# Decay to the chunk's end: eight short exponentials on ScalarE in place of two subtractions and one exponential

**Trace summary.** The page is one execution under the profiler, slowest core; times in us unless marked ns, Lnnn a source line. Parts: engine busy times, 40 slices in busy tenths (PEclk is TensorE's granted clock), DMA queues, the critical chain, the costliest instruction groups (busy, mean ns, idle before and its releaser), DMA issues.

```text
span 1741.9 us, 24708 instructions
## 1 busy us (share of the span) xinstructions
PE 1653.1 (95%) x9365; PEld 1456.4 (84%) x9365; DVE 1375.1 (79%) x1312; ACT 1086.0 (62%) x1109; POOL 126.3 (7%) x160
## 2 busy tenths in 40 slices
PE   6979799999999788999999999999999999999986
PEld 6978799999999678888888888888888888888876
DVE  5588865555647987898898998998998988988975
ACT  5453543343745335777777777777777777777765
POOL 0027400000000760000000000000000000000000
PEclk9995899999999679999999999999999999999999
DMA  9530055655464004699999999999999999999970
GB/s 321 173 122 1 1 170 194 193 181 187 140 193 151 19 1 146 234 361 348 380 352 347 371 361 344 373 360 342 368 358 352 362 359 357 360 337 380 354 275 25
DMA packets 180915, 446.43 MB, mean 256 GB/s; under 512 B 8044, under 2 KB 82424, under 8 KB 180856
## 3 DMA queue, kind: packets, MB, share of 16 engines
q1 hardware_dynamic: 180856, 445.61, 71.9%
HBM read 444.54 MB, written 1.05 MB: 256 GB/s over the span
## 4 chain that ended last, share of the span: by engine, by line
PE 60%; DVE 4%; issue 1%; ACT 1%; DVEq 0%; ACTq 0%
PE bank L540 18%; PE bank L542 18%; PE bank L541 18%; PE bank L773 2%; PE bank L783 1%; PE bank L650 1%; PE bank L637 1%; DVE X L1458 1%; DVE W L1374 1%; DVE X L1578 1%; ACT W L954 1%; DVE X L1471 0%; PE bank L803 0%; PE bank L802 0%; DVE X L1481 0%
## 5 line engine op out<-in xcount | busy, mean ns | idle before, releaser
L1374 DVE TENSOR_TENSOR W<-ring,W 128x2048 fp32r<-128x2048 f32 x421 | 963.1, 2290 | 245.7 <-ACT W L954 243.9
L954 ACT ACTIVATE W<-ring 128x2048 fp32r<-128x2048 f32 x421 | 806.4, 1918 | 338.7 <-PE bank L542 337.1
L540 PE MATMUL bank<-W,VH 128*128 128x512 f32 x896 | 351.7, 393 | 1.2 <-DVE W L1374 1.2
L542 PE MATMUL bank<-W,VL 128*128 128x512 f32 x896 | 349.1, 390 | 0.0
L541 PE MATMUL bank<-W,VH 128*128 128x512 f32 x896 | 348.7, 389 | 0.0
L540 PE MATMUL bank<-W,HH 128*128 128x512 f32 x536 | 210.9, 394 | 4.6 <-DVE HL L1789 4.6
L541 PE MATMUL bank<-W,HH 128*128 128x512 f32 x536 | 209.4, 391 | 0.0
L542 PE MATMUL bank<-W,HL 128*128 128x512 f32 x536 | 209.4, 391 | 0.0
L540 PEld LDWEIGHTS bank<-W,VH 128*128 128x128 f32 x896 | 168.2, 188 | 36.3 <-issue 2.0
L542 PEld LDWEIGHTS bank<-W,VL 128*128 128x128 f32 x896 | 168.2, 188 | 35.3
L541 PEld LDWEIGHTS bank<-W,VH 128*128 128x128 f32 x896 | 168.3, 188 | 33.8
(11 more groups left out here) (262 smaller groups left out, 2291.8 us busy)
## 6 DMA issues: line engine op xcount, KB each, us to landing
ring<-in_w_exp_gate_dram SPq DMA_DIRECT2D x112, 1024.0 KB, 5.8
ring<-in_w_exp_up_dram SPq DMA_DIRECT2D x112, 1024.0 KB, 5.3
ring<-in_w_exp_down_dram SPq DMA_DIRECT2D x112, 1024.0 KB, 5.2
ring<-in_w_in_dram SPq DMA_DIRECT2D x34, 1024.0 KB, 5.7
ring<-in_w_dense_gate_dram SPq DMA_DIRECT2D x11, 1024.0 KB, 5.2
ring<-in_w_dense_up_dram SPq DMA_DIRECT2D x11, 1024.0 KB, 5.3
ring<-in_w_dense_down_dram SPq DMA_DIRECT2D x11, 1024.0 KB, 5.0
ring<-in_w_out_dram SPq DMA_DIRECT2D x8, 1024.0 KB, 5.9
```

The source lines that it names most:

```text
L540: mm(out, left[0], right[0], start=start, stop=False, skip_group_check=True)
L542: return mm(out, left[1], right[0], start=False, stop=stop, skip_group_check=True)
L954: fn(W[:, n % SPLIT_RING, 0, :], ring[:, n % RING, :], ACT.Copy).then_inc(high_ready, 1)
L1374: tt(W[:, s, 1, :], ring[:, n % RING, :], W[:, s, 0, :].bitcast(F32), ALU.subtract).then_inc(split_ready, 1)
```

**Timings so far.**

- median of 3 runs (range): 1743.42 us (1740.79 to 1743.63)
- profiled execution, its span: 1743.69 us, 1741.9 us
- busy over the span: TensorE 95%, VectorE 79%, ScalarE 62%, GpSimd 7%
- L1471, the subtractions of plane 6: 24 instructions, median 944 ns, of 123.1 to 645.9 us
- L1073, the exponential of plane 6: 12 instructions, median 630 ns
- L1073 waits for L1471: 15.6 us in 12 waits

**Reference program.**

```python
def step(state, inp):
    q_c, k_c, v_c, g_c = inp
    b = jnp.cumsum(g_c, axis=-2)
    o_inter = jnp.einsum('bhck,bhkv->bhcv', q_c * jnp.exp(b), state)
    diff = b[:, :, :, None, :] - b[:, :, None, :, :]
    decay = jnp.exp(jnp.where(mask, diff, 0.0)) * mask_f
    scores = jnp.einsum('bhtsk,bhsk->bhts', q_c[:, :, :, None, :] * decay, k_c)
    o = o_inter + jnp.einsum('bhts,bhsv->bhtv', scores, v_c)
    b_last = b[:, :, -1:, :]
    state = (jnp.exp(b_last[:, :, 0, :])[..., None] * state
             + jnp.einsum('bhsk,bhsv->bhkv', k_c * jnp.exp(b_last - b), v_c))
    return state, o
```

**Change tried.** VectorE no longer writes plane 6. ScalarE reads the running sums itself, with scale -1 and the chunk's total as a per-partition bias, in one instruction for each chunk of 64 tokens and direction: eight of 64 elements a partition in place of one of 512. `diff_ready` counts four steps for a unit in place of five, and ScalarE has no wait ahead of plane 6.

```diff
@@ ScalarE, for each unit @@
-                        act.wait_ge(diff_ready, 5 * n + (1, 3, 4)[i])
+                        act.wait_ge(diff_ready, 4 * n + (1, 3, 4)[i])
...
-                    act.wait_ge(diff_ready, 5 * n + 5)
-                    fn(xb[:, 6, :, :], xb[:, 6, :, :], ACT.Exp).then_inc(exp_ready, 1)
+                    for turn in range(2):
+                        for c in range(T // CHUNK):
+                            d, at = (c + turn) % 2, slice(c * CHUNK, (c + 1) * CHUNK)
+                            last = fn(xb[:, 6, turn, at], G[:, d, u, at], ACT.Exp, scale=-1.0, bias=TOT[:, d, u, c:c + 1])
+                    last.then_inc(exp_ready, 1)
@@ VectorE, difference(u, part) @@
-                    if part == 3:
-                        for turn in range(2):
-                            last = tt(both_ways(xb, (6 * 2 + turn) * T, CHUNK, 0),
-                                      part_of(TOT, turn * 24 + u * 4, [[(25, -23)[turn], 2], [2, 2], [0, CHUNK]]),
-                                      by_chunk(G, u, turn), ALU.subtract)
-                        last.then_inc(diff_ready, 1)
@@ VectorE, where the parts stand @@
-                        for i in range(4):
+                        for i in range(3):
                             difference(0, i)
...
                         if u == 0:
-                            difference(1 + g // 4, g % 4)
-                        elif g < 4 and u < 4:
+                            if g % 4 < 3:
+                                difference(1 + g // 4, g % 4)
+                        elif g < 3 and u < 4:
                             difference(u + 2, g)
```

More of the change, by code:

```diff
@@ L1065, in mixer @@
                         if i == 0:
-                            act.wait_ge(diff_ready, 5 * n + 2)
+                            act.wait_ge(diff_ready, 4 * n + 2)
                             fn(xb[:, 1, :, :], xb[:, 0, :, :], ACT.Exp, scale=-1.0).then_inc(exp_ready, 1)
```

**Outcome.** New time over old: 0.9959, so close to no change.

The changed kernel takes 1735.17 us (median of 9 runs, 1733.24 to 1738.67), the kernel before, run beside it, 1743.42 us (9 runs). The ratio is 0.9959, with a 95% interval of 0.9948 to 0.9971: 8.25 us less, 0.3 to 0.5% by the interval.

A forecast was written before the change was run, and what follows sets the result against it. The prediction took the scans' chain of waits through VectorE as the bound: 16.9 us of subtractions on it, two thirds kept, ScalarE charged nothing, so 1743.4 - 11 = 1732 us, 8 in 10 between 1725 and 1739 us.

The forecast's parts named there:

- the chain of waits in the scans: Both layers' scans: the chain goes through VectorE for much of the stage; layer 1's removed subtractions stand there for 8.45 us.
- both layers as alike: Scans of layers 0 and 1: layer 1's 8.45 us on the chain, taken for two layers alike, would be 16.9 us.
- the gain kept: Both layers' scans: two thirds of the 16.9 us of subtractions on the chain comes back, about 11 us.
- a unit or two a layer: Scans: this many head units counted as bound by TensorE, where a shorter VectorE queue gives nothing.
- part of the others: Scans, remaining head units: part of them counted as caught by TensorE or GpSimd soon after; no separate size given.
- ScalarE's extra work: ScalarE in the scans: 1.3 us more per unit, charged at nothing given the dropped wait and 43.0 us of idle time.
- 240 ns for 64 elements: ScalarE's short exponentials: about 240 ns each by the line through two measured passes, eight being 1.9 us instead of 0.63 us.

**Why the prediction was right, and which term was too large.**

Main cause of the 8.25 us (1743.42 to 1735.17 us): VectorE's queue is shorter by the subtractions, and where TensorE was waiting for that queue, its work starts earlier. It is not ScalarE's new form. With the subtractions gone and wide exponentials in place of the short ones (the chunk totals left out) the kernel took 1735.37 us, as fast as the change at 1735.17 us; with the subtractions kept and only the exponential cut into eight it took 1742.28 us, as the kernel before, 1.0002 of it (0.9988 to 1.0016). Both runs leave ScalarE's wait for the subtractions tied to the subtractions themselves, and no run takes that wait away alone. Against it speaks the chain of waits in layer 1's scan, which has VectorE's and TensorE's instructions in it and no exponential, before or after. Nor is it the granted clock: at a mean clock of 0.964 over the whole kernel, eleven runs of the kernel before took 1741.65 to 1743.55 us and three of the changed one 1733.24 to 1735.17 us. It has to be held apart, though: over all its runs the kernel before went from 1738.71 us at 0.969 to 1746.51 us at 0.959, nearly as much as the change gives.

The direction and the range were right: 1732 us was forecast, 8 in 10 between 1725 and 1739 us, and 1735.17 us measured.

That the chain of waits in the scans goes through VectorE was right. TensorE's gap ahead of the first score fell from 8.46 to 6.17 us in layer 0, and from 8.44 to 6.17 us in layer 1. The prediction also took both layers as alike, from the chain of layer 1 alone; by the traces the two layers gained alike in units 0, 1 and 4.

The term that was too large was the gain kept. The subtractions of five of six units stood on the chain in layer 1, 8.45 us, so 16.9 us for two layers alike, and two thirds of that, 11 us, were to be kept. Measured is 8.25 us, half. The two thirds were a judgement, not a sum by unit. By the traces the units differ.

- Units 0 and 1 (the six units of key channels are numbered 0 to 5) gave 3.04 us a layer of the 3.46 us that their subtractions had on the chain. TensorE's first score came 2.28 us earlier, more than the 1.73 us of unit 0's subtraction, because a product of VectorE behind it (L1481 before, L1478 after) also fell, from 1.74 to 1.21 us. But three of VectorE's next steps then ran beside GpSimd's products and took 0.69 us longer. With the change in unit 0 alone TensorE's first ten products in a row with the values (line L650) came 20.24 us after VectorE's first difference of the scan, in place of 21.83 us. With the full change they came after 18.51 us: unit 1's subtraction gave all of its 1.73 us there. TensorE lost 0.28 us again in its next gap, which it had not had before.
- Unit 4 gave 1.71 us a layer, nearly all of its 1.74 us: TensorE's gap behind it fell from 3.11 to 1.40 us.
- Units 2 and 3 gave nothing in layer 0, where TensorE is busy without a break at a granted clock of 0.50. In layer 1 the subtraction of unit 2 had 1.51 us on the chain, where TensorE's clock had risen for a time; in the changed kernel the clock was 0.50 there and TensorE busy without a break.
- Unit 5, with 1.74 us on the chain, gave little or nothing that lasts: with the subtractions of units 2, 3 and 5 put back the scans were 0.34 and 0.38 us longer than with the full change.

That a unit or two a layer would be bound by TensorE was foreseen, and that part of the others would be caught; that unit 5 would be lost whole was not. With clock differences left out this sums to 2 x (3.04 + 1.71) = 9.5 us; the scans of the two traces are 9.08 us shorter.

The rest of the freed time can be followed. The subtractions took 21.2 us of VectorE. 10.6 us of that turned into longer idle time ahead of its masks, which wait for TensorE's scores (29.2 to 39.8 us); 9.1 us made the scans shorter; and the last 1.5 us went to its other instructions, as VectorE was busy 19.7 us less, not 21.2. With the change only in units 0, 1 and 4, half of the subtractions, the scans were just 0.7 us longer than with the full change, and VectorE's waits were back at 29.6 us: the other half of the subtractions had filled time in which VectorE would have waited. That kernel took 1737.01 us, 6.4 us less than before; its interval of time alone (0.9951 to 0.9978) would also hold half the gain, so the placement rests on the traces. Whole scans of single traces are weak evidence: with only the exponential cut into eight, and all of VectorE's work in place, they were 4.1 and 2.8 us shorter than in the trace before, at a higher granted clock (0.70 and 0.62 in layer 0). The short stretches are firm: TensorE's stretch from the scores ahead of unit 4's subtraction to the products behind it took 8.64 or 8.65 us in each layer with it in place (before, and with unit 0 alone changed), 8.10 us with only the exponential cut into eight, and 6.94 to 6.97 us in all three without it.

That ScalarE's extra work is free was right. Its size came out right in part by luck: 240 ns for 64 elements was the estimate, and 242 ns was measured without a bias operand, but 333 ns with the chunk total as bias, as the change has it. The block of eight is 2.00 us long, where 1.9 us was forecast, because each instruction starts 238 ns after the one before, ahead of its end. It no longer waits for VectorE (7.8 us a layer before), and GpSimd's queue takes its result later anyway: ahead of the decay to the chunk's end GpSimd stood idle 1.4 us in layer 0's scan before, and 0.1 us after. Even with the wait kept, eight short exponentials didn't show in the time: GpSimd waited 2.2 us, and the kernel took 1742.28 us.

The Trainium skill, "ScalarE: Activation LUTs", section "What ACT_TABLE_LOAD costs", gives 186 ns + 0.833 ns an element for an activation with immediates, about 93 ns more for a pointer operand, and an overlap of about 93 ns between neighbours. An estimate from these figures for 64 elements is 239 ns with immediates and 332 ns with one pointer, and 146 and 239 ns from start to start. The traces agree: 242 and 333 ns, and the blocks of 1.28 and 2.00 us are eight instructions with 148 and 238 ns from start to start.

A larger role for TensorE's clock was tried and not shown. With extra matmuls in the wait ahead of the first score the kernel before took 1740.49 us and the changed one 1735.8 us, 4.7 us apart. The clock fell to 0.50 in both for part of the scan, so what a full clock throughout would give stays open. The clock does add a difference between single traces: in layer 1 the kernel before had it at 0.76 and 1.00 for 600 to 608 us, where the changed one stood at 0.50 on the same work, and lost 1.15 us of its lead.

**What to carry to other kernels.**

Taking an instruction away from a queue that stands on the chain gives at most the idle time of the engine behind it, gap by gap. Put the removed duration beside that engine's next gap, unit by unit, before summing: here unit 4's subtraction of 1.74 us stood ahead of a TensorE gap of 3.11 us and gave 1.71 us, and in layer 0 those of units 2 and 3 had no gap behind them and gave nothing. It is an upper bound: unit 5's had small gaps behind it (0.21 us next) and gave nothing that lasts. An engine with idle time can take work in a worse form (here 2.00 us in place of 0.63 us) at no cost that shows, if its result is wanted late. And before two traces of a kernel are compared over a whole stage, compare the granted clock in them: the same work took 93.41 us in one trace and 89.30 us in another.

**What the runs showed of the hardware that was not expected.**

VectorE's instructions are longer where they run beside GpSimd's. GpSimd and VectorE around 637 us in the kernel after:

```profile
636.97 1.95 POOL L1330 TENSOR_TENSOR X<-X,Q 128x256 f32<-128x256 f32 x2
...
637.67 1.53 DVE L1583 TENSOR_TENSOR X<-X 128x256 f32<-128x256 f32 x1
```

An addition of 256 elements takes 0.41 us when GpSimd is idle at its start (624.99 us in the same trace) and 1.53 us here, from 637.67 to 639.20 us, while GpSimd's pair runs to 638.92 us. The subtractions themselves had a shortest time of 411 ns and a median of 944 ns. So part of a VectorE duration in such a stage goes with GpSimd's work, and taking an instruction out moves the overlap: with the subtractions gone, the 36 differences of a layer (L1458 before, L1461 after) grew from 22.5 to 24.9 us in layer 0, while VectorE's twelve products there (L1479 and L1481 before) fell from 13.6 to 11.0 us.

The Trainium skill, "SBUF — State Buffer", section "SBUF: two separate sides", calls the port pair of VectorE and GpSimd an exclusive lock, held for a whole instruction, and counts VectorE instructions with two SBUF inputs among those that take it, against a GpSimd instruction that reads SBUF. The trace is in line with that: the 1.53 us addition has two such inputs, starts while GpSimd's pair runs and ends 0.28 us behind it. Which instruction held what was not measured by itself.
